# Result products in two column halves, and score products ahead of state products, in a hybrid decoder step

**Trace summary.** How to read it: one execution, slowest core, us unless ns; L and a number is a source line. 1 busy time by engine, 2 the same in 40 slices (tenths; PEclk the granted TensorE clock), 3 DMA queues, 4 the chain that set the end, 5 groups by cost and what they waited for, 6 DMA issues and landing times.

```text
span 1990.2 us, 37561 instructions
## 1 busy us (share of the span) xinstructions
PE 1939.8 (97%) x13438; PEld 1089.9 (55%) x13438; DVE 1664.5 (84%) x4128; ACT 902.8 (45%) x2374; POOL 305.9 (15%) x288
## 2 busy tenths in 40 slices
PE   6999999999999999999999999999999999999898
PEld 4555555555555555444465555555555555554443
DVE  7888888888888888765478888888888888887776
ACT  7844445544444546332266444445444444462100
POOL 3011111111111111030011111111111111111100
PEclk9999999999999999999999999999999999999999
DMA  9222222222222225896642222222222222358752
GB/s 340 53 44 52 61 50 50 50 50 60 61 50 50 50 51 146 165 264 178 189 144 62 51 68 55 50 50 50 50 57 57 54 58 53 73 148 187 176 148 96
DMA packets 303430, 184.16 MB, mean 93 GB/s; under 512 B 267847, under 2 KB 277000, under 8 KB 303180
## 3 DMA queue, kind: packets, MB, share of 16 engines
q1 hardware_dynamic: 287348, 151.36, 31.3%
q0 software_dynamic: 7424, 29.43, 4.2%
q10 hardware_dynamic: 8568, 2.18, 0.5%
HBM read 85.24 MB, written 41.06 MB: 63 GB/s over the span
## 4 chain that ended last, share of the span: by engine, by line
PE 85%; DVE 9%; ACT 3%; issue 2%; DMA 1%; DVEq 0%; ACTq 0%
PE J L594 53%; PE J L1352 14%; PE W L1024 2%; PE W L1120 2%; PE W L1150 1%; PE W L1138 1%; PE W L1109 1%; DMA ST<-ST 1%; PE J L1084 1%; ACT W L578 1%; PE T L1129 1%; DVE W L585 1%; PE W L1051 1%; PE W L1039 1%; PE W L1044 1%
## 5 line engine op out<-in xcount | busy, mean ns | idle before, releaser
L594 PE MATMUL J<-W,uT_mix 128*128 128x512 f16 (+2 forms) x3072 | 609.2, 355 | 5.6 <-DVE W L585 4.8
L594 PE MATMUL J<-W,x_mix 128*128 128x512 f16 (+2 forms) x3072 | 603.9, 353 | 3.6 <-issue 2.3
L594 PEld LDWEIGHTS J<-W,uT_mix 128*128 128x128 f16 x3072 | 296.3, 99 | 276.8 <-issue 12.0
L594 PEld LDWEIGHTS J<-W,x_mix 128*128 128x128 f16 x3072 | 295.5, 98 | 270.6 <-issue 6.4
L1471 ACT ACTIVATE PB<-J,out_scale 128x512 f32<-128x512 f32 (+2 forms) x224 | 133.2, 595 | 301.3 <-PE J L594 292.3
L1352 PE MATMUL J<-W,EM_qkR_mix 128*128 128x512 f16 x480 | 115.3, 379 | 0.0
L2468 POOL TENSOR_TENSOR ST<-HH,ge 128x512 f32<-128x512 f32 x32 | 41.4, 1294 | 428.4 <-DVE HH L1911 428.4
L2477 POOL TENSOR_TENSOR ST<-ST,ge 128x512 f32<-128x512 f32 x32 | 67.9, 2121 | 230.6 <-DVE ST L1958 230.6
L1352 PE MATMUL J<-W,x_mix 128*128 128x512 f16 x400 | 99.6, 389 | 0.0
L1435 ACT ACTIVATE sc_xr<-sc_xr,small 128x128 f32<-128x128 f32 x256 | 98.5, 386 | 0.0
L1352 PE MATMUL J<-W,uT_mix 128*128 128x512 f16 x400 | 97.5, 383 | 0.0
(11 more groups left out here) (489 smaller groups left out, 3549.5 us busy)
## 6 DMA issues: line engine op xcount, KB each, us to landing
W<-in_w_in POOLq DMA_DIRECT2D x8, 2048.0 KB, 10.8
mix_d<-ST SPq DMA_DIRECT2D x32, 512.0 KB, 2.6
sc_xr<-in_x_prompt SPq DMA_DIRECT2D x20, 512.0 KB, 4.0
sc_xr<-x SPq DMA_DIRECT2D x20, 512.0 KB, 3.8
ST<-in_w_in POOLq DMA_DIRECT2D x4, 2048.0 KB, 12.5
W<-in_w_out SPq DMA_DIRECT2D x4, 2048.0 KB, 8.1
PB<-in_x_prompt SPq DMA_DIRECT2D x6, 512.0 KB, 3.9
x<-PB SPq DMA_DIRECT2D x6, 512.0 KB, 4.1
```

The costliest lines, as they stand in the source:

```text
L594: mm = nc.tensor.matmul(out, stationary(k, a), moving[:, k, b, :], start=(k == 0 and n == 0), stop=(k == KT - 1 and n == 2))
```

**Old kernel.**

- median of three runs: 1990.07 us (1989.31 to 1994.45)
- the profiled execution: 1992.03 us, span 1990.2 us
- TensorE, matmul: 1939.8 us busy (97%), 13438 instructions
- TensorE, weight load: 1089.9 us (55%)
- VectorE: 1664.5 us (84%)
- ScalarE: 902.8 us (45%)
- GpSimd: 305.9 us (15%)
- chain that ended last: TensorE 85%, VectorE 9%, ScalarE 3%, issue 2%, DMA 1%

**Reference program.**

```python
# mLSTM, one chunk (C: state, n: normaliser)
w_intra = jnp.exp(d_log - m_t[..., None]) * jnp.einsum('bhtd,bhsd->bhts', qc, kc)
num = (w_inter[..., None] * jnp.einsum('bhtd,bhde->bhte', qc, C)
       + jnp.einsum('bhts,bhse->bhte', w_intra, vc))
nq = w_inter * jnp.einsum('bhtd,bhd->bht', qc, n) + jnp.sum(w_intra, axis=-1)
h = num / jnp.maximum(jnp.abs(nq), jnp.exp(-m_t))[..., None]
C_new = decay[..., None, None] * C + jnp.einsum('bhs,bhsd,bhse->bhde', w_s, kc, vc)
...
# retention, one chunk (S: state)
scores = jnp.einsum('bhtd,bhsd->bhts', qc, kc) * d_mat
o = (jnp.einsum('bhts,bhse->bhte', scores, vc)
     + inter[..., None] * jnp.einsum('bhtd,bhde->bhte', qc, S))
S_new = full[:, None, None] * S + jnp.einsum('hs,bhsd,bhse->bhde', tail, kc, vc)
```

**Patch.** Each result product of `m_out` and `r_out` is made in two halves of 64 result rows (64 columns of the stationary operand), each into its half of the partitions of the same bank. In `m_scores` and `r_scores` the four score products stand ahead of the four state products, where each pair of heads had its scores and then its state products. The products, their operands, the waits and the signals are otherwise the same.

```diff
--- before.py
+++ after.py
@@ -1108,6 +1108,7 @@
                     for h in (2 * i, 2 * i + 1):
                         MM(odd_bank(h)[:, i * P:(i + 1) * P], qkM[half(h), 2 + i, :], qkM[half(h), i, :],
                            start=True, stop=True)
+                for i in range(PAIRS):
                     for h in (2 * i, 2 * i + 1):
                         mm = MM(odd_bank(h)[:, 256 + 65 * i:321 + 65 * i], qkM[half(h), i, :],
                                 CN[half(h), i, :], start=True, stop=True)
@@ -1117,7 +1118,9 @@
                 pe.wait_ge(E["wM_ready"], n + 1)
                 pe.wait_ge(E["kw_ready"], n + 1)
                 for h in range(M_HEADS):
-                    MM(B[3][:, h * 65:(h + 1) * 65], EM[:, slot(h), :], vaug[:, h, :], start=True, stop=True)
+                    for c in range(2):
+                        MM(B[3][half(c), h * 65:(h + 1) * 65], EM[:, slot(h), half(c)], vaug[:, h, :],
+                           start=True, stop=True)
                 for h in range(M_HEADS):
                     mm = MM(B[3][half(h), 260 + 65 * (h // 2):325 + 65 * (h // 2)], kw[:, h * HD:(h + 1) * HD],
                             vaug[:, h, :], start=True, stop=True)
@@ -1147,8 +1151,9 @@
                 pe.wait_ge(E["kt_ready"], n + 1)
                 pe.wait_ge(E["m_out_read"], n + 1)
                 for h in range(R_HEADS):
-                    MM(B[3][:, h * HD:(h + 1) * HD], WR[:, slot(h), :], PB[:, RV + h * HD:RV + (h + 1) * HD],
-                       start=True, stop=True)
+                    for c in range(2):
+                        MM(B[3][half(c), h * HD:(h + 1) * HD], WR[:, slot(h), half(c)],
+                           PB[:, RV + h * HD:RV + (h + 1) * HD], start=True, stop=True)
                 for h in range(R_HEADS):
                     mm = MM(B[3][half(h), 256 + HD * (h // 2):320 + HD * (h // 2)], kt[:, h * HD:(h + 1) * HD],
                             PB[:, RV + h * HD:RV + (h + 1) * HD], start=True, stop=True)
```

**After the run.** Run time went down by 1.4%.

| | before | after |
|---|---|---|
| median | 1989.69 us (4 runs) | 1962.62 us (1959.71 to 1964.5, 4 runs) |
| profiled execution, span | 1992.03 us, 1990.2 us | 1961.81 us, 1960.0 us |
| TensorE matmul busy | 1939.8 us | 1903.7 us |
| VectorE busy | 1664.5 us | 1665.1 us |
| instructions | 37561 | 38585 |

The ratio of after to before is 0.9858, 95% interval 0.9838 to 0.9879: 27 us less, where 12 us less was forecast (1978 us, at the lowest 1971).

A forecast was written before the change was run, and what follows sets the result against it. The prediction took TensorE to bound the prompt stage; savings in the result and score groups summed to about 0.40 us a chunk, by 32 chunks 12.8 us, giving 1978 us, range 1971 to 1986 us.

The forecast's parts named there:

- step 3: Result groups of a chunk: halving saves 0.28 us in mLSTM and 0.08 us in retention, the latter up to 0.15 us.
- Step 1: Prompt stage: TensorE, busy 200.00 us of 200, is the bound, so time off its stream in a chunk shortens the end.
- Step 2: Result groups: half products run at the state updates' pace, about 0.048 us each, so sixteen take 0.76 us.
- Step 4: Score groups: sixteen matmuls stay at 1.04 us; dropping two switches between score and state products saves 0.00 to 0.05 us.
- Step 5: Whole kernel: about 0.40 us a chunk by 32 chunks gives 12.8 us, a little lost near a layer's two ends.
- The other side: Result products: sixteen in a row go at 0.065 us, 0.2 us more in a chunk, 1996 us; slower had chance 0.04.

**Why the prediction was wrong: the narrow product's pace held a fee.**

**The cause of the gain.** The halved result products run two at a time, one in each column half of TensorE. The form of a product is the size of its stationary operand, rows by columns: 128x128 before, 128x64 in halves. A wide f32 matmul of these groups costs 0.105 us (0.84 us for eight behind products of their own form; one by one, their starts are 0.112 us apart). A narrow one starts 0.058 us behind a narrow one in the same column half, so two of them would cost about what one wide one does; but one in the other half starts together with it, so that a narrow matmul costs 0.029 us. So eight wide matmuls, 0.84 us, became sixteen narrow ones at 0.46 us in each of the two groups, 0.76 us in a chunk; the other 0.2 us of the 0.94 us that a chunk became shorter is a change of form that the mLSTM group no longer pays (step 3).

With the halves alone the kernel took 1960.5 us against 1990.0; with the scores' new order alone 1988.1, a ratio of 0.9999. With the halves ordered so that neighbours lie in the same column half it took 1974.9 us: 12 of the 27 us were gone, and a chunk took 46.28 us in place of 45.72 (46.66 before). Not all was gone, because the upper half's matmuls began after five of the eight lower ones, and did not wait for all of them.

**Step 1, that TensorE's stream in a chunk sets the end: right.** TensorE is busy for 200 of 200 us in the middle of the layer before and after, VectorE for 176.7 and then 180.2 us. With every half product made twice, a chunk grew by 0.94 us, and each of its two groups by 0.46 us.

**Step 2, the pace of the narrow form: this is the step that failed.** The forecast took 0.38 us for the eight state updates, divided by eight to 0.048 us, and charged sixteen half matmuls at that: 0.76 us. But the 0.38 us was a group with an entry in it. Doubling the half products, with the form unchanged, added 0.46 us for sixteen matmuls, 0.029 us each. The rest of the 0.38 us, 0.38 - 8 x 0.029 = 0.15 us, is what TensorE loses on going from the 128-wide to the 64-wide form. It shows by itself once a narrow group stands ahead: the unchanged state updates fell to 0.23 us. So the forecast counted this entry three times in a group, once in the state updates and twice in the sixteen halves, where it is paid once. The forecast named the entry into the narrow form, as something that might bring retention's saving to 0.15 us, and kept the 0.048 us all the same; in the score groups it did set the 0.14 us of an entry apart. Charged rightly, the 24 narrow matmuls of a group cost 0.15 + 24 x 0.029 = 0.85 us, and 0.85 us is what both groups take.

```profile
545.12 0.62 PE W L1122 x16
545.74 0.23 PE W L1125 x8
...
558.50 0.62 PE W L1155 x16
559.12 0.23 PE W L1158 x8
```

**Step 3, what a group saves: mis-sized by the same 0.3 us in both, as it rests on step 2.** Forecast were 0.28 us in mLSTM and 0.08 us in retention; measured 0.57 and 0.37. Each is short by 0.29 us, and 16 x (0.048 - 0.029) = 0.30. The two groups differ by 0.2 us because mLSTM also saves a change of form: its wide products stood behind the attention's 64x64 products and took 1.04 us, where retention's, behind 128x128 projections, took 0.84. Before, the mLSTM group paid two changes, 0.20 us from 64x64 to 128x128 and 0.15 us from there to the 128x64 state updates; now it pays one, about 0.16 us (0.62 - 16 x 0.029) from 64x64 to 128x64. Retention pays one before and after, into the 128x64 form. That a change of form is a price of its own was tried without any halving: with the mLSTM state updates put ahead of the whole-width products, the transposes behind fell from 0.59 to 0.44 us and the kernel by 4.2 us (0.9978, 0.9968 to 0.9989).

```profile
551.94 0.44 PE T L1129 x4
```

**Step 4, that the scores' new order saves next to nothing: right.** 0.00 to 0.05 us was forecast and 0.00 measured: 0.42 + 0.17 + 0.28 + 0.17 us became 0.65 + 0.39 us. Score and state products have the same form (64 rows, 128 columns), and the group takes as long with one switch between them as with three.

**Step 5, that a chunk's saving counts 32 times, less a little near the ends of a layer: right in kind.** 32 x 0.94 = 30.1 us, and 27.1 us were measured, with an interval from 24 to 32 us. A part is lost at the start of the first layer, where TensorE waits for VectorE. The timeline of after has it: the transposes that open a chunk's rows (L1089) are 46.72 us apart between 155.53 and 202.25 us, as long as any chunk before. A wait of 0.68 us for VectorE ahead of the retention result products stands in most of what was saved. To 248.61 us the distance is 46.36, with a wait of 0.44 us for VectorE in it, and then 45.72 (294.32 us).

```profile
155.53 0.27 PE L1089 MATMUL T<-k,PB 128*4 128x128 f32 x1
...
191.99 0.69 PE L1155 MATMUL W<-PB,WR_nu_kt_xr 128*64 128x64 f32 x16 [0.68 <-DVE WR_nu_kt_xr L2136]
...
202.25 0.27 PE L1089 MATMUL T<-k,PB 128*4 128x128 f32 x1
...
213.88 0.38 PE L1100 MATMUL T<-thirds,k 96*128 96x128 bf16 x4 [0.44 <-DVE sm L2043]
...
248.61 0.27 PE L1089 MATMUL T<-k,PB 128*4 128x128 f32 x1
...
294.32 0.27 PE L1089 MATMUL T<-k,PB 128*4 128x128 f32 x1
```

The same waits explain much of why doubling the half products cost 23 us and not 29.7: its trace has neither of the two, as the longer products fill them. After the first five chunks its transpose started at 296.30 us, only 2.0 us behind the 294.32 us of the change as made, where five chunks of 0.94 us would be 4.7. So 2.7 us went there (0.8 us of it was a start that came earlier), and 2.1 us between the last chunk of the first layer and the sixth of the second; the rest is not traced.

The profiled spans differ by 30.2 us, 3 us more than the medians. The profiled execution of before lies 2 us above its median, and its stretch from 764.61 to 1086.54 us, between the two layers, took 321.9 us, where the same stretch is 317.6 in after, 317.9 with the new order alone and 317.4 with the half products doubled. The granted clock of this stretch is 0.98 in before and 1.00 in after; but with the halves alone it took 321.4 us too, at 0.99. So it varies from one execution to another, and no part of the change explains it.

**The other side.** The danger that the forecast named was that sixteen matmuls in a row would fall to the 0.065 us of the score groups, for lack of a backlog. With thirty-two in a row the sixteen more still took 0.029 us each: there is no such limit here.

**What may lie behind the fee and the pace.** Here two column halves start at once, and a change of form costs 0.15 to 0.20 us, while a change of half within a form costs nothing. The Trainium skill's page "TensorEngine Tiling (Array Packing)", section Key Properties, says that different tiles can load weights and multiply in parallel. It also says: "Changing tiling mode (not just tile) drains the TensorE". The trace agrees with both: the halves start in pairs, and a fee stands at each change of form; that the fee is a drain no run shows by itself.

What sets the paces was not tried by itself here. The Trainium skill's page "TensorE: Matmul & The Clock Gate", section LDWEIGHTS (loading the stationary operand), gives the load time as the stationary operand's columns divided by 1.2 per ns, an estimate of 107 ns for 128 columns and 53 for 64. The 0.112 us between the starts of wide matmuls and the 0.058 us between narrow ones in the same half are 5 to 10% above it. The records of the loads themselves, which overlap one another, last 0.192 and 0.137 us; these are longer than the page's figures, and differ by 0.055 us for 64 columns, near the page's 53 ns. What speaks for the load is also that wide products with 64 columns moving take about as long as transposes with 128 moving (0.84 us for eight, 0.44 us for four).

**What to carry to other kernels.**

Small f32 products (here 64 or 65 columns moving) with a whole-width stationary operand can be worth splitting into column halves, if neighbours in the program alternate between the halves: here the matmuls of four products went from 0.84 us to 0.46 us. The entry into the narrow form, 0.15 us, was no new cost, because the state updates behind had paid it before.

When a pace is read from a group in the profile, take it from a group whose forerunner has the same form, or divide what two groups of different length differ by; a short group's mean contains its entry.

And group products by form. The changes from 128x128 to 128x64 and back, and from 64x64 to either, cost TensorE 0.15 to 0.20 us each here. Moving the wide products next to the wide transposes spared one of them, and was worth 4.2 us with no product changed.

**What the runs showed of the hardware that was not expected.**

- The halves' partners need not be neighbours. With all lower halves ahead of all upper ones, three state updates (lower half) started among the last upper halves that stand ahead of them in the program: at 548.45, 548.56 and 548.62 us, before the halves' last start at 548.62. Matmuls of different column halves start out of the order of the program there, and in each of the 32 mLSTM groups of that trace three do.
- For the same reason, as it seems, the first upper half started when only five of the eight lower ones had. This made the wrong order cost 0.28 us in a group and not 0.46. Why it came after five was not tried.
- The same narrow matmul cost 0.048 us by the mean of a group of eight behind a wide one, 0.039 by the mean of sixteen behind another form, and 0.029 at the margin.
